# Four neighbouring rows of the down weights to a partition, and gate and up columns read four apart

## The edit

A down weight buffer now takes four neighbouring rows of the matrix in each partition: partition p holds hidden rows 4p to 4p + 3, one stretch of 16 KB in HBM, where it was four stretches of 4 KB. Chunk j of the hidden activations must then hold hidden columns j, j + 4, j + 8 and so on. So TensorE reads the gate and up blocks with a step of four columns in SBUF: as stationary operand in `gate_up`, as moving operand in `gate_up_small`. The number of matmuls, their sizes and the bytes loaded stay the same.

```diff
         def expert(q, e):
             if q < 2:
                 return t["moe_w_gate" if q == 0 else "moe_w_up"][0, e].rearrange("(p k) n -> p (k n)", k=KD)
-            return t["moe_w_down"][0, e].rearrange("(k p) n -> p k n", p=P)
+            return t["moe_w_down"][0, e].rearrange("(p k) n -> p (k n)", k=FC)
 
         def load(b, q, e):
             s = w_odd[q] if b else w_slot[EVEN[q]]
-            dst = wset[b][q] if q < 2 else wset[b][q].rearrange("p (k n) -> p k n", k=FC)
-            sp.dma_start(dst, expert(q, e)).then_inc(s, 16)
+            sp.dma_start(wset[b][q], expert(q, e)).then_inc(s, 16)
...
                         for a in range(parts):
-                            o = (2 * h + f) * P + a * m
-                            ins = mm(bank[q + h][a * m:a * m + m, f * n:f * n + n], w[:, k, o:o + m], rows[:, k, 0:n],
+                            dealt = w[:, k, :].rearrange("p (r j) -> p j r", j=FC)[:, 2 * h + f, a * m:a * m + m]
+                            ins = mm(bank[q + h][a * m:a * m + m, f * n:f * n + n], dealt, rows[:, k, 0:n],
                                      start=k == 0, stop=k == KD - 1)
...
                 for h in range(2):
-                    ins = mm(to[64 * h:64 * h + 64, 0:256], rows[:, k, 0:64], w[:, k, 256 * h:256 * h + 256],
+                    dealt = w[:, k, :].rearrange("p (r j) -> p j r", j=FC)[:, 2 * h:2 * h + 2, :]
+                    ins = mm(halves(to[64 * h:64 * h + 64, :], P), rows[:, k, 0:64], dealt,
                              start=k == 0, stop=k == KD - 1)
```

## What the kernel has to compute

```python
# t: 640 x 1024, w_gate and w_up: 16 x 1024 x 512, w_down: 16 x 512 x 1024
hid = jax.nn.silu(jnp.einsum('td,edf->tef', t, w_gate)) * jnp.einsum('td,edf->tef', t, w_up)
y = jnp.einsum('tef,efd->td', hid * gate[:, :, None].astype(hid.dtype), w_down)
```

## The kernel as it stood

| what | value |
|---|---|
| median of 3 runs | 693.13 us (692.11 to 693.92) |
| profiled execution: time | 692.17 us |
| profiled execution: span | 690.3 us |
| TensorE busy (PE) | 648.1 us, 94% |
| weight loads busy (PEld) | 436.9 us, 63% |
| DMA, mean over the span | 269 GB/s |
| chain that ended last: PE / DMA | 85% / 9% |
| line 1955, matmuls (both sets of buffers) | 1536 and 896 matmuls |
| line 1963, matmuls from one set (slots) | 256 matmuls, 28.7 us |

### One profiled run, no edit

One profiled execution on the slowest core, in us unless ns is written; L12 is line 12 of the kernel. 1 busy time (PEld: TensorE's weight loads), 2 busy tenths in 40 slices (PEclk: granted clock), 3 DMA queues, 4 the chain that ended last, 5 costly groups with the idle time before them and its releaser, 6 DMA issues.

```text
span 690.3 us, 13770 instructions
## 1 busy us (share of the span) xinstructions
PE 648.1 (94%) x5890; PEld 436.9 (63%) x5890; DVE 260.8 (38%) x546; ACT 136.7 (20%) x313; POOL 157.3 (23%) x183
## 2 busy tenths in 40 slices
PE   3899999999999999999989999999999989998875
PEld 2657546556446776544579795967687758755832
DVE  5310099910035884232368612022112111212176
ACT  6112200111146774211131010000010001001112
POOL 6127940810024541041104301000000000000050
PEclk9999999999999999999999999999999999999997
DMA  9996860606967303094196998979999999999783
GB/s 324 387 310 115 251 244 1 244 0 271 314 229 306 123 2 124 0 347 171 45 380 241 347 370 300 389 279 371 392 395 353 398 382 377 399 385 422 298 312 147
DMA packets 50736, 185.47 MB, mean 269 GB/s; under 512 B 7504, under 2 KB 9961, under 8 KB 46320
## 3 DMA queue, kind: packets, MB, share of 16 engines
q1 hardware_dynamic: 43408, 163.18, 63.6%
q0 software_dynamic: 7152, 21.32, 9.9%
q10 hardware_dynamic: 112, 0.04, 0.0%
HBM read 162.28 MB, written 22.31 MB: 267 GB/s over the span
## 4 chain that ended last, share of the span: by engine, by line
PE 85%; DMA 9%; issue 2%; DVE 1%; ACT 1%; POOL 1%; SPq 1%; POOLq 0%; ACTq 0%; DVEq 0%
PE bank L1955 17%; PE bank L1653 12%; PE bank L1778 10%; PE bank L1973 5%; PE bank L1717 5%; PE bank L1982 4%; PE bank L1658 4%; PE bank L1963 4%; PE bank L1596 4%; DMA slots<-in_moe_w_up 4%; PE bank L1614 3%; DMA slots<-in_w_ada 3%; PE bank L1812 2%; PE bank L1672 2%; PE bank L1936 2%
## 5 line engine op out<-in xcount | busy, mean ns | idle before, releaser
L1955 PE MATMUL bank<-rc,rb 128*64 128x108 f32 (+6 forms) x1536 | 89.5, 256 | 6.6 <-issue 4.7
L1955 PEld LDWEIGHTS bank<-rc,rb 128*64 128x64 f32 (+1 forms) x1536 | 87.9, 146 | 7.0 <-issue 4.5
L1653 PE MATMUL bank<-ra,slots 128*128 128x512 f32 x192 | 83.3, 594 | 0.0
L1778 PE MATMUL bank<-slots,rc 128*128 128x512 f32 x160 | 69.9, 593 | 0.0
L1653 PEld LDWEIGHTS bank<-ra,slots 128*128 128x128 f32 x192 | 36.2, 190 | 45.2 <-issue 44.3
L956 DVE SCALAR_TENSOR_TENSOR re<-re,cwT 128x670 f32<-128x670 f32 x60 | 52.3, 944 | 0.0
L610 ACT ACTIVATE rb<-bank 128x512 f32<-128x512 f32 (+1 forms) x64 | 30.3, 524 | 109.5 <-PE bank L1653 49.7
L1778 PEld LDWEIGHTS bank<-slots,rc 128*128 128x128 f32 x160 | 29.9, 190 | 34.9 <-issue 34.9
L1528 POOL COPY gi<-ridx 128x1 uint32<-128x1 uint32 x14 | 3.5, 250 | 202.4 <-PE bank L1936 189.9
L1409 POOL TENSOR_TENSOR mod<-mod,vecT 128x8 f32<-128x8 f32 (+1 forms) x8 | 19.6, 2452 | 125.2 <-ACT mod L610 125.1
L1281 DVE TENSOR_TENSOR re<-re,bank 128x256 f32<-128x256 f32 (+7 forms) x22 | 8.0, 368 | 99.8 <-PE bank L1955 99.8
(11 more groups left out here) (317 smaller groups left out, 864.2 us busy)
## 6 DMA issues: line engine op xcount, KB each, us to landing
slots<-in_w_ada SPq DMA_DIRECT2D x10, 2048.0 KB, 13.9
slots<-in_moe_w_gate SPq DMA_DIRECT2D x8, 2048.0 KB, 12.6
rb<-in_moe_w_gate SPq DMA_DIRECT2D x8, 2048.0 KB, 14.9
slots<-in_moe_w_up SPq DMA_DIRECT2D x8, 2048.0 KB, 15.7
slots<-in_moe_w_down SPq DMA_DIRECT2D x8, 2048.0 KB, 16.2
rb<-in_moe_w_up SPq DMA_DIRECT2D x8, 2048.0 KB, 14.6
rb<-in_moe_w_down SPq DMA_DIRECT2D x8, 2048.0 KB, 13.8
scratch_yd<-rb SPq DMA_DIRECT2D x1, 7680.0 KB, 21.2
```

The lines of the kernel that those rows point to most:

```text
L1653: ins = mm(b[:, :], w[:, k, m * P:(m + 1) * P], hT[:, k, 0:NLAT], start=k == 0, stop=k == KD - 1)
L1778: ins = mm(b[:, :], mT[:, k, i * P:(i + 1) * P], wo[k // 4][:, k % 4, 512 * hf:512 * hf + 512], start=k == 4, stop=k == 3)
L1955: ins = mm(bank[q + h][a * m:a * m + m, f * n:f * n + n], w[:, k, o:o + m], rows[:, k, 0:n], start=k == 0, stop=k == KD - 1)
```

## Forecast, written ahead of the run

The prediction took TensorE to bound the expert stage (busy 272 of 284 us). It summed 693.1 - 1 (down weight load) + 0 (spread reading) = 692 us, with a range of 687 to 708 us.

## On the chip

New time over old: 1.152, so slower.

The kernel became slower: 798.76 us (797.47 to 799.35), against 693.17 us before. The ratio is 1.152, with an interval of 1.150 to 1.154.

What follows compares the result with a forecast made beforehand.

Steps and rivals of the forecast that it cites:

- TensorE bounds the expert stage: Expert stage: TensorE busy 272 of 284 us, so a gain needs less TensorE work or fewer waits for weights.
- the load of the down weights is worth 0 to 2 us: Expert stage: down weights in 16 KB rows land at best 0.5 us sooner a load, shortening TensorE's waits by 0 to 2 us.
- the spread reading is free: Gate and up matmuls: reading every fourth column costs about nothing, as the transposes at line 1936 seemed to show; 0 us.
- The slow end: Gate and up matmuls: spread reading slows stationary loads (719 us) or the moving operand (728 us by itself); slower 0.31.
- two spread loads of 64 columns side by side: Eight experts, 1024 pairs: if a pair can't beat 110 ns, against 85 ns now, 26 us are added, for 719 us.
- half speed of the moving operand: Five small experts, 7.06 us each: a slower moving operand adds up to 35 us, for 728 us by itself.
- The rule of lines: SBUF reads by TensorE: each access to a new 16-byte line pays a penalty, and four f32 columns are 16 bytes.

## Looking back

### Why the prediction was wrong

**The main cause.** TensorE reads f32 columns that lie 16 bytes apart at about half speed. With a step of four columns, 128 records of matmuls with a stationary operand of 128 columns took 30.03 us where contiguous ones took 14.46 (the trace has two records for an f32 matmul), and a small expert, whose weights move, took 14.61 us for 7.06. With a step of two, 8 bytes, they took 15.25 and 7.41 us and the kernel 693.19 us; with a step of eight, 30.68 and 14.88 us and the kernel 802.25. The change chose the smallest step of those measured that pays this price, on the engine that had 12 us of idle time in a stage of 291. Reading this way added 119.5 us to the three kinds of gate and up matmuls, of which 10.7 came back as idle time that TensorE no longer had and 3.5 after the last expert: 105.3 us.

**That TensorE bounds the expert stage** was right. Its matmuls were busy for 279 of 291 us, and 105.3 of the 119.5 us that they gained in length reached the end.

**That the load of the down weights is worth 0 to 2 us** was about right. With that load changed alone the kernel took 690.6 us against 692.83, a ratio of 0.998 with an interval of 0.996 to 1.000. The weights landed 1.0 to 1.2 us sooner, where 0.5 was reckoned. In the changed kernel there is hardly a wait left that it could shorten: TensorE idles for 1.4 us of the stage.

**That the spread reading is free** is the step that failed. It rested on the transposes of the gathered tokens: they load 128 columns with a step of eight, and eight of them took 0.88 us, as long as eight contiguous matmul records (0.89). But a transpose isn't an f32 matmul. Done as ordinary matmuls by the identity, on the same data with the same step, those eight transposes took 3.81 us: each became two records, and each record's weight load took 334 ns where it had taken 187 as a transpose. The row was read rightly and stood for the wrong kind of instruction. It did not even show that the step costs a transpose nothing: contiguous transposes elsewhere in the kernel load in 141 ns, though eight of them take 0.87 us all the same. Why a transpose's longer load does not slow it is not shown here. The Trainium skill (TensorE: Matmul & The Clock Gate, Terms) speaks of a transpose mode that is faster for FP32. This case agrees that f32 transposes run faster: one record of 110 ns where the matmul takes two of 238.

**The slow end** named the right mechanisms and priced them too low. One was that two spread loads of 64 columns side by side can't beat the 110 ns of one spread load of 128 columns, again taken from the transposes. That made 26 us on the eight experts with blocks of 64, and 38.4 came, at 121 ns a pair. The three experts with blocks of 128 it put at nothing, and they lost most, 43.5 us, since one such load measured 30.03 us / 128 = 235 ns. The other was half speed of the moving operand. It was sized well, up to 35 us against 37.6. Each had a sum of its own, 719 and 728 us, and both lay outside the stated range, which ended at 708 us. Together they made 61 us, a sum that was never drawn, where 119.5 came.

**The rule of lines.** The Trainium skill (SBUF — State Buffer, Door 1: The DMA port swizzle, the note on cachelines) says that two or more accesses must fall on a line of 16 bytes for full bandwidth. The runs agree: where the reading set the pace, two f32 columns in 16 bytes cost about 5%, and one in 16 bytes cost 107 to 108%. The prediction quoted this rule and, because of one trace row, gave the slow end less than a third. The same note gives four f32 as a step that is still free. Here the measurement decides: with a step of four, 14.46 us became 30.03, nearly the price of a step of eight (30.68).

### What to carry to other kernels

When a layout change makes TensorE read an f32 operand with a step, keep at least two wanted columns in 16 bytes: a step of two gave rows of 8 KB in place of 4 KB for the down weights at no measured cost to the kernel (693.19 us), a step of four cost 105 us. A step of three was not tried. Before an instruction in the trace is taken as evidence for another, see that it is the same operation in the same mode, and not only the same shape: here a count of records (one for a transpose, two for a matmul) would have told them apart. Compare it also with its own contiguous form: weight loads of 141 ns against 193 stood in the trace before the change. And look at who has slack: moving work from the DMA layout to TensorE's operands pays only where TensorE waits for the DMA by more than the reading costs, and here it waited 12 us at most.

### What the runs showed of the hardware

- The price is nearly the same for either operand: 2.08 times (30.03 / 14.46) where a stationary operand of 128 columns sets the pace, 2.07 times (14.61 / 7.06) where the moving operand of 256 columns does.
- It does not grow much with the step: 30.03 us at 16 bytes, 30.68 at 32.
- Spread loads did not follow the clock: with the transposes done as matmuls, sixteen records took 3.99 us at a granted clock of 1.00 and 4.01 us at 0.50 (the lower of its two levels), in a stretch that followed 2.1 us of idle TensorE.
- Two blocks of 64 columns side by side in the array pay it at the same time: 256 records took 15.3 to 15.5 us, 121 ns a pair, about half of the 235 ns that one load of 128 spread columns takes.
- With the load so slow, 72 and 120 moving columns cost the same (283 ns a record), where contiguous loads gave 227 and 266.
- As ordinary f32 matmuls, eight transposes took two records for one, and with a step of eight 3.81 us in place of 0.88.
- As a transpose, the step of eight lengthened a weight load of 128 columns from 141 to 193 ns and left eight of them at 0.88 us (0.87 contiguous).
